# Expert weights fetched and given back in halves of a piece: 384 transfers of 1 MB in place of 192 of 2 MB

## The diff under test

Each piece is loaded by two DMAs of 128 rows by 8 KB, columns 0 to 2047 and 2048 to 4095 of its rows, one after the other in the same queue, to the same place as before. Each half has a semaphore of its own: 20 are needed, of which 14 are semaphores that earlier stages used (`load_in`, `ma_in`, `wr_in`, one of `qkv_in`), so the counts waited for start from what those stages left (`EARLIER_LOADS`). PE waits for the first half ahead of its first four products and for the second ahead of the other four, and adds 1 to `moe_used` after each half. SP waits for the half that lay in the place before it loads a half. The counts that ACT and DVE wait for are doubled. What is computed, its order on PE, and the number of places stay.

```
-                sp.dma_start(moe_row[moe_slot(n)], moe_piece(n // PIECES, n % PIECES)).then_inc(moe_in[moe_slot(n)], 16)
+            def moe_load_half(n, half):
+                cols = slice(half * D, (half + 1) * D)
+                sp.dma_start(moe_row[moe_slot(n)][:, cols], moe_piece(n // PIECES, n % PIECES)[:, cols]).then_inc(moe_in[2 * moe_slot(n) + half], 16)
...
-                sp.wait_ge(moe_used, before + 1)
-                if n == PRE + WIDE:
-                    sp.dma_start(gate2_b[:], ...)
-                moe_load(n)
+                for half in range(2):
+                    sp.wait_ge(moe_used, 2 * before + half + 1)
+                    if n == PRE + WIDE and half == 0:
+                        sp.dma_start(gate2_b[:], ...)
+                    moe_load_half(n, half)
...
             def gate_up(pair, k):
                 n = PIECES * pair + k
-                pe.wait_ge(moe_in[moe_slot(n)], moe_count(n))
                 for b in range(4):
+                    if b % 2 == 0:
+                        moe_here(pe, n, b // 2)
                     ...
-                mm.then_inc(moe_used, 1)
+                    if b % 2:
+                        mm.then_inc(moe_used, 1)
...
-                sc.wait_ge(moe_used, PIECES * pair + KD)
+                sc.wait_ge(moe_used, 2 * (PIECES * pair + KD))
...
-                ve.wait_ge(moe_used, PIECES * pair + KD + 2 * b + 2)
+                ve.wait_ge(moe_used, 2 * (PIECES * pair + KD + 2 * b + 2))
```

More of the change, by code:

```diff
@@ L87, in first_acc @@
     return LT + AT + (LT * block if block < 2 else 2 * LT + AT * (block - 2))
+EARLIER_LOADS = [1] * 4 + [len(range(i, 8 * MODB, MOD_RING)) for i in range(MOD_RING)] + [len(range(i, NW, 3)) for i in range(3)] + [HEADS // 2]
 SLOTS = [(w, tile) for w in range(W_KV, NW) for tile in range(tiles_of(w))]
@@ L530, in build_layer @@
         member_set, ix_full = sem("member_set"), sem("ix_full")
-        moe_in = [sem(f"moe_in{i}") for i in range(PRE - 4)] + load_in
+        moe_in = [sem(f"moe_in{i}") for i in range(2 * PRE - len(EARLIER_LOADS))]
+        moe_in += load_in + ma_in + wr_in + qkv_in[0:1]
         moe_used = sem("moe_used")
@@ L575, in moe_count, with moe_here @@
         def moe_count(n):
-            loads = 1 if n < PRE else 2 if n < PRE + WIDE else (n - PRE - WIDE) // RING + 3
-            return 16 * (loads + (moe_slot(n) >= PRE - 4))
+            return 1 if n < PRE else 2 if n < PRE + WIDE else (n - PRE - WIDE) // RING + 3
+        def moe_here(eng, n, half):
+            at = 2 * moe_slot(n) + half
+            before = at - (2 * PRE - len(EARLIER_LOADS))
+            eng.wait_ge(moe_in[at], 16 * (moe_count(n) + (EARLIER_LOADS[before] if before >= 0 else 0)))
         def moe_piece(pair, i):
@@ L697, in _ @@
             sp.dma_start(x1[:], t["tokens"].rearrange("(t p) n -> p t n", p=P)).then_inc(xr_in, 16)
+            def moe_load_half(n, half):
+                cols = slice(half * D, (half + 1) * D)
+                sp.dma_start(moe_row[moe_slot(n)][:, cols], moe_piece(n // PIECES, n % PIECES)[:, cols]).then_inc(moe_in[2 * moe_slot(n) + half], 16)
             def moe_load(n):
-                sp.dma_start(moe_row[moe_slot(n)], moe_piece(n // PIECES, n % PIECES)).then_inc(moe_in[moe_slot(n)], 16)
+                moe_load_half(n, 0)
+                moe_load_half(n, 1)
             sp.wait_ge(tr_free, PREP * HEADS)
@@ L727, in _ @@
                 before = n - PRE if n < PRE + WIDE else n - WIDE if n < PRE + WIDE + RING else n - RING
-                sp.wait_ge(moe_used, before + 1)
-                if n == PRE + WIDE:
-                    sp.dma_start(gate2_b[:], modrow_d[1:2, :].partition_broadcast(P)).then_inc(gate2_in, 16)
-                moe_load(n)
+                for half in range(2):
+                    sp.wait_ge(moe_used, 2 * before + half + 1)
+                    if n == PRE + WIDE and half == 0:
+                        sp.dma_start(gate2_b[:], modrow_d[1:2, :].partition_broadcast(P)).then_inc(gate2_in, 16)
+                    moe_load_half(n, half)
             for b in range(MODB):
@@ L1240, in down @@
                 for j in range(4):
+                    if j % 2 == 0:
+                        moe_here(pe, n, j // 2)
                     f = 4 * (i % 2) + j
@@ L1244, in down @@
                                        start=(f == 0), stop=(f == KF - 1))
-                mm.then_inc(moe_used, 1)
+                    if j % 2:
+                        mm.then_inc(moe_used, 1)
             for pair in range(PAIRS):
```

## The program it belongs to

```
def expert_choice_ffn(h, w_router, w_gate, w_up, w_down):
    cap = EC_CAPACITY_FACTOR * T // N_EXPERTS          # 64 tokens per expert
    aff = softmax(h @ w_router)                         # (T, 16)
    g, idx = lax.top_k(aff.transpose(0, 2, 1), cap)
    xs = h[idx]                                         # 16 x 64 x 2048
    a = einsum('becd,edf->becf', xs, w_gate)            # w_gate: 16 x 2048 x 1024
    u = einsum('becd,edf->becf', xs, w_up)              # w_up:   16 x 2048 x 1024
    y = einsum('becf,efd->becd', silu(a) * u, w_down) * g   # w_down: 16 x 1024 x 2048
    return zeros.at[idx].add(y)
```

## The kernel as it stood

| | |
|---|---|
| median of 3 runs | 2028.58 us |
| profiled execution, its own time | 2028.04 us |
| its span, first to last instruction | 2026.2 us |
| PE busy | 1925.3 us (95%) |
| loads of gate/up pieces | 128 of 2048 KB, 20.8 us median from issue to landing |
| loads of down pieces | 64 of 2048 KB, 30.4 us |
| loads of w_mod, in the first stages | 96 of 1024 KB, 5.6 us |

### Its profile

One profiled execution on the slowest core, in us unless ns is written; L12 is line 12 of the kernel. 1 busy time (PEld: TensorE's weight loads), 2 busy tenths in 40 slices (PEclk: granted clock), 3 DMA queues, 4 the chain that ended last, 5 costly groups with the idle time before them and its releaser, 6 DMA issues.

```text
span 2026.2 us, 25842 instructions
## 1 busy us (share of the span) xinstructions
PE 1925.3 (95%) x10180; PEld 1230.2 (61%) x10180; DVE 835.5 (41%) x1721; ACT 435.2 (21%) x1143; POOL 176.9 (9%) x404
## 2 busy tenths in 40 slices
PE   4999999999999999999999999999989899998988
PEld 2588787888878888888887343535344253534423
DVE  5657877772256655544434040312213031221303
ACT  4332222222156555542222000000000000000000
POOL 0004112101133222200000000000000000000000
PEclk9999999999999999999999999999999999999999
DMA  9957888783032111242248999999999999999998
GB/s 400 421 199 285 318 296 295 290 296 141 27 114 80 45 46 45 95 170 104 104 191 362 426 394 429 428 428 427 427 428 428 429 425 428 428 427 428 428 426 352
DMA packets 79096, 603.32 MB, mean 298 GB/s; under 512 B 7792, under 2 KB 25456, under 8 KB 36224
## 3 DMA queue, kind: packets, MB, share of 16 engines
q1 hardware_dynamic: 65376, 590.06, 71.8%
q10 hardware_dynamic: 13168, 10.03, 1.5%
q0 software_dynamic: 432, 1.57, 0.2%
HBM read 584.84 MB, written 16.79 MB: 297 GB/s over the span
## 4 chain that ended last, share of the span: by engine, by line
PE 58%; DMA 9%; DVE 3%; ACT 2%; issue 1%; POOL 0%; ACTq 0%; DVEq 0%; POOLq 0%
DMA arena<-in_w_gate_up 9%; PE SM L1213 8%; PE TM L1213 8%; PE SM L1243 6%; PE TM L1243 6%; PE TR L1160 2%; PE TM L978 2%; PE MJ L1160 2%; PE SM L944 2%; PE MJ L869 1%; PE MJ L873 1%; PE SM L949 1%; PE SN L1200 1%; PE TM L969 1%; ACT arena L1423 1%
## 5 line engine op out<-in xcount | busy, mean ns | idle before, releaser
L1213 PE MATMUL SM<-arena 128*64 128x512 f32 x1024 | 245.4, 599 | 40.4 <-DMA arena<-in_w_gate_up 40.4
L1213 PE MATMUL TM<-arena 128*64 128x512 f32 x1024 | 242.6, 592 | 0.0
L1807 DVE SCALAR_TENSOR_TENSOR arena<-arena,csil 128x512 f32<-128x512 f32 x240 | 180.5, 752 | 50.1 <-DMA arena<-in_w_mod 41.2
L1213 PEld LDWEIGHTS SM<-arena 128*64 128x64 f32 x1024 | 70.0, 136 | 179.2 <-issue 177.6
L1213 PEld LDWEIGHTS TM<-arena 128*64 128x64 f32 x1024 | 78.1, 137 | 141.7 <-issue 141.7
L1243 PE MATMUL SM<-arena 128*64 128x512 f32 x512 | 116.6, 604 | 1.1 <-DVE arena L2155 0.9
L1243 PE MATMUL TM<-arena 128*64 128x512 f32 x512 | 116.9, 598 | 0.0
L1304 ACT ACTIVATE wh<-wr 128x2048 fp32r<-128x2048 f32 (+1 forms) x32 | 58.7, 1834 | 189.7 <-PE TN L773 142.9
L2063 DVE TENSOR_TENSOR brow<-cst,rope_t 128x512 f32<-128x512 f32 x8 | 5.5, 693 | 226.9 <-PE MJ L1186 226.8
L1524 ACT CAST y_hi<-arena 128x512 fp32r<-128x512 f32 x32 | 19.8, 619 | 368.7 <-DVE arena L2107 368.7
L771 PE MATMUL SM<-wh,h_hi 128*128 128x512 f32 (+1 forms) x224 | 88.4, 394 | 6.8 <-DVE h_lo L1742 6.8
(11 more groups left out here) (357 smaller groups left out, 3495.2 us busy)
## 6 DMA issues: line engine op xcount, KB each, us to landing
arena<-in_w_gate_up SPq DMA_DIRECT2D x128, 2048.0 KB, 20.8
arena<-in_w_down SPq DMA_DIRECT2D x64, 2048.0 KB, 30.4
arena<-in_w_mod SPq DMA_DIRECT2D x96, 1024.0 KB, 5.6
wr<-in_w_na SPq DMA_DIRECT2D x24, 1024.0 KB, 7.0
wor<-in_w_out SPq DMA_DIRECT2D x8, 2048.0 KB, 7.7
xT<-in_tokens_t SPq DMA_DIRECT2D x4, 1536.0 KB, 12.8
arena<-in_w_qkv SPq DMA_DIRECT2D x8, 640.0 KB, 4.8
wr<-in_w_qa SPq DMA_DIRECT2D x4, 1024.0 KB, 17.9
```

What stands on the lines that cost most here:

```text
L1213: mm = pe.matmul(GU[b][64 * e:64 * e + CAP, :], xsT[:, k, 64 * e:64 * e + CAP], w[:, 2 * (b // 2) + e, (b % 2) * NB:(b % 2 + 1) * NB], sta ...
L1807: ve.scalar_tensor_tensor(acc, row, c, acc, ALU.mult, ALU.add).then_inc(mod_step, 1)
```

## Timing with the edit

The edit hardly moved the run time (+0.45%).

The changed kernel takes 2038.36 us (median of 7 runs, 2035.56 to 2039.85) where the kernel before takes 2028.02 us in the same round (7 runs). The ratio is 1.0045, 95% interval 1.0035 to 1.0054: slower, by 10.3 us by the medians and about 9 us by the ratio. The forecast was 2037.0 us, slower, in a range of 2031 to 2042.5.

A forecast was written before the change was run, and what follows sets the result against it. The prediction took the DMA's weight stream to bound 1210 to 1973 us, and PE the time after. 11.9 − 1.74 − 1.74 = +8.4 us on the kernel before gave 2037.0 us, range 2031 to 2042.5.

The forecast's parts named there:

- Smaller transfers: Weight stream from 1210 us on: rows of 8 KB flow at 421.0 GB/s, not 427.6, costing 11.9 us (10.1 to 13.8).
- Rival A: Weight stream: smaller packets cost only part, if half then 2031 us, no change; chance 0.10.
- rival B: Weight stream: smaller packets cost nothing and both gains of halves remain, 2023 to 2025 us, faster; chance 0.07.
- Places given back by halves: At 1186 to 1210 us, where DMA waits for PE: first half freed earlier, gaining 1.74 us (0 to 3.85).
- Arrivals by halves: After the last gate/up piece: only the second half's products follow its landing, gaining 1.74 us (0 at worst).
- the last down halves arrive just in time: At the end: the eighth down piece lands 39.85 us after the last gate/up piece, needed at 40.04, fitting by 0.2 us.
- More waits and issues: SP's 192 more loads and PE's 192 more waits: at most 1.3 us, most likely nothing.
- One sign that the prediction named: In the profile after, PE idles about 10 us more.
- rival C: SP's load queue holds too few transfers and runs dry once per pair: +21 us on top, 2058 us; chance 0.05.
- Rival D: Each of the stream's 155 further transfers pays a fixed 2.6 us: +400 us, 2430 us; shares the chance left over.
- the 193 us: Extra stream time if loads of 1 MB reached only 341 GB/s, by the Trainium skill's rule for DMA sizes.

The follow-up runs named there:

- the first two experiments: Kernel before with each piece in two transfers of 1 MB, rows still 16 KB: 2028.69 us; kernel before with one transfer per piece, rows of 8 KB: 2040.37 us.
- the seventh experiment: Run with rows of 32 KB, changed to halves for pieces 10 to 40 and 183 only, and fewer long transfers (17): 2025.78 us, 0.9987 of the kernel before.
- the first experiment: Kernel before, with each piece fetched by two transfers of 1 MB taking every second row, rows still 16 KB: 2028.69 us, ratio 0.9998.

## Looking back

### Why the prediction was right

**Smaller transfers, +11.9 us (10.1 to 13.8).** Measured +10.96 from piece 30 to 183, +11.95 in the kernel with contiguous halves, +12.12 with one transfer of short rows. The term was taken from another stream of the same trace with rows of the same length, and it carried over to 421 GB/s exactly. The prediction spoke of smaller packets and put no cost on the transfer as such; the first two experiments show that this is the right part. Rival A, half the cost, and rival B, none, are out. The Trainium skill's page "DMA: Bandwidth & Descriptors", section "Why small descriptors are slow (HBM only)", speaks of some three cycles of overhead a packet, from which the prediction took an estimate of 4.4 us; the direction agrees, the size measured here is two and a half times that, and the measurement decides.

**Places given back by halves, −1.74 us (−3.85 to 0).** Mis-sized for this run: −0.70 in the profile after. The DMA had still 377 GB/s in the stretch at 1186 us; against its own 421 that is a loss of 2.5 us where it was 3.85. The mechanism is there: over the three kernels with whole pieces up to 30, piece 30 lands 120.34 to 121.82 us after the first product; over the six with halves of 8 KB there, 118.52 to 120.25, and the means lie 2.0 us apart. A single execution shows between 0.1 and 3.3 of it. What makes single loads land 0.5 to 1.7 us late in this stretch was not found out.

**Arrivals by halves, −1.74 us (0 at worst).** Measured −2.09 in the profile after, −2.13 with contiguous halves. 1.8 us is the products of the first half with the shorter step from landing to start (0.04 us and not 0.14); the other 0.3 lies behind the last down piece, where whole-piece kernels scatter as much (53.3 to 54.3 us). That the last down halves arrive just in time was right, and so was its tightness: in the kernel after the last one lands at 2023.89 us and its first product starts at 2024.16, and with whole down pieces and the lead of the seventh experiment PE waited for two of them.

**More waits and issues, 0 to 1.3 us.** Nothing of it is seen on the path. One sign that the prediction named did not come: PE does not idle some 10 us more, but 2 us less (628.00 − 590.64 = 37.4 us of the stream in place of 39.5). The prediction reckoned with PE's work on a piece as it was. But as the profile counts busy time, a starved piece now takes PE 3.88 us (4.97 − 0.64 − 0.45) in place of 3.65, because the up products start on a wait of their own and no longer 1.74 us behind the gate products. In the stream the DMA hides this.

SP's issues do what rival C feared, without its price. SP's load line of the kernel after (issue ns min/median/max):

```profile
L710 SPq DMA_DIRECT2D arena<-in_w_gate_up x256: 327/328/6282, 887.6 to 1957.6; - x128
L710 SPq DMA_DIRECT2D arena<-in_w_down x128: 327/2130/7242, 1130.6 to 1997.3; - x128
```

SP stands in an issue for 2.13 us in the median of the down loads. By the issue and landing times of the loads it goes with how many are out: with up to nine out no issue took over 1.0 us, with ten it is 2.13 us in the median. In the first experiment, whose loads of 1 MB have half as many rows, up to twelve were out, and no issue with ten or more out took over 1.1 us. The DMA's share stays at 1.01: this full queue did not run dry. Rival D, a fixed price for each transfer, would be 2430 us and is refuted by the first experiment most directly. The prediction called the 193 us beside it the same price as D's 400 us; it is half of that, and neither is there, since loads of 1 MB ran at 421 to 427 GB/s.

So the mechanism was right: the row costs, and the two ends give a little back. That the sum agrees to 0.2 us (+8.4 forecast, +8.17 by the table) is in part luck. The stream cost 0.9 us less than was said, one gain was 1.0 us smaller and the other 0.35 larger, and these misses cancel; and the 1.25 us ahead of the first product, for which the forecast had no term, bring the profiles to +9.4 and lie within the scatter of this kernel's runs (2035.56 to 2039.85 us).

### What to carry to other kernels

Where a stream of loads is the bound and its queue is never empty, count rows and not transfers: splitting a load by rows was free here, splitting its rows in two cost 9 ns for each further row on each engine, 1.5% of the stream at 8 KB. Waiting for and giving back smaller parts paid only at the two ends of this stream, where something else is waited for, and by about 2 us at each; do it there and leave the middle whole. Before forecasting the price of a size, look for another stream in the same trace that already has it.

### What was not expected of the hardware

The price of a row is nearly the same from 4 to 32 KB: 9.7 ns, 9.0 ns, and 0.035 us for 4 rows, 8.8 ns.

PE's clock does not go by the length of one idle gap alone, as these traces show. In the mean it stood at 1.00 over the streams of the kernels before and after. But in the changed kernel it fell behind a gap of 2.17 us, and the next two groups of eight products took 2.52 and 3.03 us in place of 1.94. In the run with rows of 32 KB it fell behind gaps of 3.39 and 4.96 us, and did not fall behind one of 3.36 us. Two stretches, of the kernel after (the gap ends at 1842.69 us) and of the run with rows of 32 KB (it ends at 1383.21 us):

```profile
1843.00:1848.00 5.00, 5.00 (x18) 1.33 (x16) 0.00 (x0) 0.00 (x0) 0.00 (x0) 0.66 1.01 421
1383.00:1388.00 5.00, 4.79 (x24) 2.00 (x26) 0.00 (x0) 0.00 (x0) 0.00 (x0) 1.00 1.01 429
```

What decides between them is not shown. A gain in transfers that makes PE wait longer at a stretch can be paid back in its clock, as in the run with rows of 32 KB.
